# Broadcasting the stabiliser rows by TensorE instead of by DMA, a half-height second product, and an earlier wait for split weights

**Trace summary.** One profiled execution on the slowest core, in us unless ns is written; L12 is line 12 of the kernel. 1 busy time (PEld: TensorE's weight loads), 2 busy tenths in 40 slices (PEclk: granted clock), 3 DMA queues, 4 the chain that ended last, 5 costly groups with the idle time before them and its releaser, 6 DMA issues.

```text
span 1608.1 us, 18797 instructions
## 1 busy us (share of the span) xinstructions
PE 1551.2 (96%) x7157; PEld 1280.5 (80%) x7157; DVE 801.1 (50%) x890; ACT 585.5 (36%) x783; POOL 209.4 (13%) x228
## 2 busy tenths in 40 slices
PE   7999999997999998999999999799999999999997
PEld 6888888885887886788888887688888877888876
DVE  3434434326366745543344233777888865433244
ACT  5222222223465413422222223466666633222222
POOL 4555455103110002000000000100000000000001
PEclk9999999998899998999999999799999999999999
DMA  5544444231142231322322322022122232332321
GB/s 173 157 143 150 137 151 149 94 101 53 53 115 73 79 105 53 105 87 95 104 92 92 105 104 78 27 79 77 54 78 64 67 105 82 102 105 79 103 79 53
DMA packets 136071, 152.91 MB, mean 95 GB/s; under 512 B 3248, under 2 KB 123180, under 8 KB 136028
## 3 DMA queue, kind: packets, MB, share of 16 engines
q1 hardware_dynamic: 131580, 137.40, 27.1%
q0 software_dynamic: 4304, 14.88, 3.3%
q10 hardware_dynamic: 144, 0.04, 0.0%
HBM read 150.08 MB, written 2.23 MB: 95 GB/s over the span
## 4 chain that ended last, share of the span: by engine, by line
PE 62%; DVE 2%; POOL 1%; ACT 1%; issue 1%; POOLq 0%; ACTq 0%; DVEq 0%
PE ps L1572 19%; PE ps L1574 19%; PE ps L1573 19%; PE ps L1849 1%; POOL xT L530 1%; PE ps L1859 1%; PE ps L1832 1%; PE ps L1858 1%; PE ps L1831 1%; DVE acc L1048 1%; PE ps L1636 0%; POOL xT L585 0%; PE ps L1768 0%; DVE tt L1067 0%; PE ps L1833 0%
## 5 line engine op out<-in xcount | busy, mean ns | idle before, releaser
L1572 PE MATMUL ps<-ah,wh 128*128 128x512 f32 x1504 | 601.3, 400 | 15.9 <-DVE al L1040 9.3
L1574 PE MATMUL ps<-ah,wl 128*128 128x512 f32 x1504 | 590.1, 392 | 0.0
L1573 PE MATMUL ps<-al,wh 128*128 128x512 f32 x1504 | 589.3, 392 | 0.0
L1007 DVE TENSOR_TENSOR wl<-raw,wh 128x2048 fp32r<-128x2048 f32 x94 | 215.3, 2290 | 402.6 <-ACT wh L602 402.3
L602 ACT ACTIVATE wh<-raw 128x2048 fp32r<-128x2048 f32 x94 | 179.9, 1914 | 482.2 <-PE ps L1574 482.2
L1572 PEld LDWEIGHTS ps<-ah,wh 128*128 128x128 f32 x1504 | 285.5, 190 | 73.3 <-issue 11.6
L1574 PEld LDWEIGHTS ps<-ah,wl 128*128 128x128 f32 x1504 | 284.4, 189 | 60.5
L1573 PEld LDWEIGHTS ps<-al,wh 128*128 128x128 f32 x1504 | 285.0, 190 | 55.5
L1572 PE MATMUL ps<-rh,wh 128*128 128x512 f32 x352 | 136.9, 389 | 0.0
L1573 PE MATMUL ps<-rl,wh 128*128 128x512 f32 x352 | 136.9, 389 | 0.0
L1574 PE MATMUL ps<-rh,wl 128*128 128x512 f32 x352 | 136.9, 389 | 0.0
(11 more groups left out here) (284 smaller groups left out, 1690.4 us busy)
## 6 DMA issues: line engine op xcount, KB each, us to landing
raw<-in_w_ffn_in SPq DMA_DIRECT2D x43, 1024.0 KB, 5.1
raw<-in_w_ffn_out SPq DMA_DIRECT2D x22, 1024.0 KB, 4.8
raw<-in_w_in SPq DMA_DIRECT2D x36, 512.0 KB, 4.8
raw<-in_w_in SPq DMA_DIRECT2D x14, 1024.0 KB, 5.9
ada_raw<-in_w_ada POOLq DMA_DIRECT2D x24, 512.0 KB, 4.6
raw<-in_w_mix_in SPq DMA_DIRECT2D x10, 1024.0 KB, 5.3
raw<-in_w_mix_out SPq DMA_DIRECT2D x4, 1024.0 KB, 4.9
raw<-in_w_branch_a SPq DMA_DIRECT2D x4, 1024.0 KB, 4.9
```

What stands on the lines that cost most here:

```text
L1007: nc.vector.tensor_tensor(wl[n % 2][:], raw[n % 2][:], wh[n % 2][:].bitcast(fp32), ALU.subtract).then_inc(lo_done, 1)
L1572: nc.tensor.matmul(bank, w[0], m[0], start=start, stop=False)
L1573: nc.tensor.matmul(bank, w[0], m[1], start=False, stop=False)
L1574: return nc.tensor.matmul(bank, w[1], m[0], start=False, stop=stop)
```

**Starting point.**

| | us |
|---|---|
| median of 3 runs | 1612.52 |
| lowest, highest | 1609.75, 1613.63 |
| the profiled execution, its own time | 1609.75 |
| its span in the profile | 1608.1 |
| PE busy | 1551.2 (96%) |
| PEld (weight load) busy | 1280.5 (80%) |
| DVE busy | 801.1 (50%) |
| ACT busy | 585.5 (36%) |
| POOL busy | 209.4 (13%) |
| q0, the queue of GpSimd's transfers, share of 16 engines | 3.3% |

**Task.**

```python
def mixer(xn, w_in, ...):
    bg, cg, hc, q, k, v, o, ig, fg = jnp.split(xn @ w_in, split_points, axis=-1)
...
    h_fwd = mlstm_chunkwise(qh, kh, vh, li[0], lf[0])
    h_bwd = flip(mlstm_chunkwise(flip(qh), flip(kh), flip(vh), flip(li[1]), flip(lf[1])))
...
def mlstm_chunkwise(q, k, v, li, lf):
...
    m_t = jnp.maximum(m_inter, m_intra)
    P = jnp.exp(D - m_t[..., None]) * jnp.einsum('bhctk,bhcsk->bhcts', q, k)
...
    h = numer / jnp.maximum(jnp.abs(denom), jnp.exp(-m_t))[..., None]
...
def stick_breaking_attention(q, k, v):
    for i in range(S // BLOCK_Q):
...
        z = jnp.einsum('bhqd,bhkd->bhqk', qb, kb).astype(jnp.float32) * SB_SCALE
        suffix = lax.cumsum(log_1m_beta, axis=3, reverse=True) - log_1m_beta
        w = jnp.where(mask, jnp.exp(jax.nn.log_sigmoid(z) + suffix), 0.0)
        outs.append(jnp.einsum('bhqk,bhkd->bhqd', w.astype(vb.dtype), vb))
```

**Change tried.** Four parts. The DMA round trip of `mrow` is taken out, and eight steps `bc` are put into the lists instead: TensorE multiplies a one-hot matrix (a column of the identity, spread to 128 columns) with `mrow`, and ScalarE copies the product to `Mb`; `bc` takes its turn in the two shared banks. `ql` has one half instead of two, and the second matmul of `S` takes 64 rows of both operands instead of 128; the setting to zero and the waits for it go. In `in_slot` the wait for the low weights (`lo_done`) comes ahead of the steps of the first chunk, it came behind them. In attention the waits for the emptied banks (`ve_done`, `zs_done`) come ahead of the slot, they came behind the steps of its first chunk.

```diff
--- before.py
+++ after.py
@@ -65,15 +65,15 @@
 MIXER = [(0, "qk", {0: [("gates",), ("ada", 0)], 1: [("ada", 1)], 2: [("ada", 2)], 3: [("ada", 3)], 4: [("ada", 4), ("sums",)],
                     5: [("ada", 5)], 6: [("ada", 6), ("spread",)], 7: [("ada", 7), ("rows", 0)]}),
          (0, "v", {3: [("rows", 1)]}),
-         (0, "cg", {1: [("S", 0, 0, 0), ("S", 0, 0, 1)], 2: [("S", 0, 0, 2), ("S", 0, 0, 3), ("rows", 2)],
-                    5: [("cols",)], 6: [("prep", 0, 0, 0)],
+         (0, "cg", {1: [("S", 0, 0, 0), ("S", 0, 0, 1)], 2: [("S", 0, 0, 2), ("S", 0, 0, 3), ("rows", 2)], 3: [("bc", 0, 0)],
+                    4: [("bc", 0, 1)], 5: [("cols",), ("bc", 0, 2)], 6: [("bc", 0, 3), ("prep", 0, 0, 0)],
                     7: [("vt", 0, 0), ("vt", 0, 1), ("prep", 0, 0, 1), ("weigh", 0, 0, 0)]}),
          (0, "o", {0: [("weigh", 0, 0, 1)], 2: [("mm", 0, 0, 0), ("div", 0, 0, 0)], 3: [("S", 0, 1, 0)],
                    4: [("mm", 0, 0, 1), ("S", 0, 1, 1), ("div", 0, 0, 1)], 5: [("S", 0, 1, 2), ("prep", 0, 1, 0)], 6: [("S", 0, 1, 3)],
                    7: [("prep", 0, 1, 1), ("weigh", 0, 1, 0)]}),
          (1, "qk", {0: [("weigh", 0, 1, 1)], 2: [("mm", 0, 1, 0), ("div", 0, 1, 0)], 4: [("mm", 0, 1, 1), ("div", 0, 1, 1)],
-                    5: [("hn", 0, 0)], 6: [("hn", 0, 1)]}),
-         (1, "v", {0: [("hx", 0, 0), ("hx", 0, 1)], 5: [("S", 1, 0, 0), ("S", 1, 0, 1)],
+                    5: [("bc", 1, 0), ("hn", 0, 0)], 6: [("bc", 1, 1), ("hn", 0, 1)], 7: [("bc", 1, 2)]}),
+         (1, "v", {0: [("bc", 1, 3), ("hx", 0, 0), ("hx", 0, 1)], 5: [("S", 1, 0, 0), ("S", 1, 0, 1)],
                    6: [("S", 1, 0, 2), ("hy", 0, 0), ("prep", 1, 0, 0)],
                    7: [("S", 1, 0, 3), ("hy", 0, 1), ("prep", 1, 0, 1)]}),
          (0, "hc", {0: [("weigh", 1, 0, 0), ("weigh", 1, 0, 1)], 1: [("hz", 0, 0), ("hz", 0, 1)], 2: [("vt", 1, 0), ("vt", 1, 1)],
@@ -89,7 +89,7 @@
 for _, _, during in MIXER:
     for k in sorted(during):
         for step in during[k]:
-            if step[0] in ("S", "cols", "vt", "hy"):
+            if step[0] in ("S", "cols", "bc", "vt", "hy"):
                 WORK[step] = len(WORK) + 1
 MIX_OUT = (0, 2, 3, 1)
 MIX_READ = {entry[:2]: n + 1 for n, entry in enumerate(MIXER)}
@@ -207,9 +207,8 @@
             gap = sb("gap", [P, 48], where=phase)
             qS = sb("qS", [P, T], where=phase)
             kS = sb("kS", [P, T], where=phase)
+            ql = sb("ql", [P, T], f32r, where=phase)
             cgS = sb("cgS", [P, 2, T], where=phase)
-            with ExitStack() as inner:
-                ql = sb("ql", [P, 2, T], f32r, where=inner)
             ct = sb("ct", [P, 2, T], where=phase)
             sgo = sb("sgo", [P, HEADS, T], where=phase)
             hs = sb("hs", [P, 2, T], where=phase)
@@ -283,12 +282,9 @@
         gpad, gw_hi, gw_lo, gate_mm = sem("gpad"), sem("gw_hi"), sem("gw_lo"), sem("gate_mm")
         edges = sem("edges")
         z_done, abs_done, ln_done, rows_done, erow_done = sem("z_done"), sem("abs_done"), sem("ln_done"), sem("rows_done"), sem("erow_done")
-        mrow_done = sem("mrow_done")
         wk_mm, wk_free = sem("wk_mm"), sem("wk_free")
         pf_done, so_done = sem("pf_done"), sem("so_done")
         zr_done, qk_hi, qk_lo = sem("zr_done"), sem("qk_hi"), sem("qk_lo")
-        row_out = sem("row_out")
-        row_in = [sem(f"row_in{u}") for u in range(4)]
         dg_done, E_done, p_ready = sem("dg_done"), sem("E_done"), sem("p_ready")
         u_mm, h_done, hr_done, hsr_done, hn_done = sem("u_mm"), sem("h_done"), sem("hr_done"), sem("hsr_done"), sem("hn_done")
         y_done = sem("y_done")
@@ -380,7 +376,6 @@
 
             return hid[:, j, :]
 
-        spare = nc.dram_tensor("spare", (64, T), fp32, kind="Internal").ap()
         block = ctx.enter_context(nc.Block())
 
 
@@ -553,21 +548,10 @@
             add_residual(1, 1)
 
             pool.wait_ge(slot_used, S_MIX)
-            nc.gpsimd.memset(ql[:].bitcast(fp32), 0.0)
             nc.gpsimd.memset(vS[:, :, :, P:P + 1], 1.0)
             nc.gpsimd.memset(ux[:, :, 0:1], 0.0)
             nc.gpsimd.memset(ux[:, :, T + 1:T + 2], 0.0).then_inc(edges, 1)
             add_squares(2)
-
-            pool.wait_ge(mrow_done, 1)
-            pool.dma_start(spare[:, :], mrow[:, :]).then_inc(row_out, 16)
-            pool.wait_ge(row_out, 16)
-            for p in range(2):
-                for u in range(4):
-                    if p:
-                        pool.wait_ge(E_done, u + 1)
-                    row = 32 * (u % 2) + 2 * p + u // 2
-                    pool.dma_start(Mb[:, u, :], spare[row:row + 1, :].partition_broadcast(P)).then_inc(row_in[u], 16)
             add_residual(3, 2)
 
 
@@ -741,6 +725,9 @@
                     nc.scalar.activation(erow[:], erow[:], ACT.Exp).then_inc(erow_done, 1)
                 elif kind == "cols":
                     from_work(("cols",), cT[:], lambda s: s.rearrange("p (w b r) -> p w b r", b=TB, r=64))
+                elif kind == "bc":
+                    act.wait_ge(p_ready, 4 * step[0])
+                    from_work((kind, *step), Mb[:, step[1], :])
                 elif kind == "S":
                     act.wait_ge(p_ready, 4 * step[0] + 2 * step[1])
                     from_work((kind, *step), Sx[:, step[2], :])
@@ -753,7 +740,6 @@
                     if u >= 2:
                         act.wait_ge(u_mm, u - 1)
                     act.wait_ge(dg_done, u + 1)
-                    act.wait_ge(wk_free, WORK[("cols",)])
                     for b in range(TB):
                         bias = cT[:, 0, b, row:row + 1]
                         t0, t1 = ((b + 1) * P, T) if d == 0 else (0, b * P)
@@ -1193,8 +1179,7 @@
                     chain.link(nc.vector.tensor_tensor_scan(brow[r, ::-1], frow[r, ::-1], zeros_r, 0.0, ALU.add, ALU.add))
                     chain.link(nc.vector.tensor_tensor(crow, zrow[0:64, :], brow, ALU.subtract))
                     nc.vector.tensor_tensor_scan(mrow[f, :], crow[f, :], crow[f, :], NEG, ALU.max, ALU.max)
-                    nc.vector.tensor_tensor_scan(mrow[r, ::-1], crow[r, ::-1], crow[r, ::-1], NEG, ALU.max, ALU.max).then_inc(mrow_done, 1)
-                    dve.wait_ge(mrow_done, 1)
+                    chain.link(nc.vector.tensor_tensor_scan(mrow[r, ::-1], crow[r, ::-1], crow[r, ::-1], NEG, ALU.max, ALU.max))
 
                     chain.link(nc.vector.scalar_tensor_tensor(erow[:], brow, -1.0, mrow[:], ALU.mult, ALU.subtract))
                     nc.vector.tensor_scalar(erow[:], erow[:], 88.0, None, ALU.min).then_inc(rows_done, 1)
@@ -1202,7 +1187,7 @@
 
                     p, h, d = step
                     u = 4 * p + 2 * h + d
-                    dve.wait_ge(row_in[2 * h + d], 16 * (p + 1))
+                    dve.wait_ge(wk_free, WORK["bc", p, 2 * h + d])
                     dve.wait_ge(E_done, u)
                     mask = (maskF, maskB)[d]
                     nc.vector.scalar_tensor_tensor(dg, Mb[:, 2 * h + d, :].rearrange("p (b t) -> p b t", t=P), -1.0,
@@ -1263,7 +1248,6 @@
 
                     p = step[0]
                     dve.wait_ge(*evacuated[p, "hc"])
-                    dve.wait_ge(wk_free, WORK["S", 1, 1, TB - 1])
                     for tap in (1, 0, 2):
                         for c in range(2):
                             w = pcol("conv_w", 4 * tap + 2 * p + c)
@@ -1296,11 +1280,10 @@
                     nc.vector.scalar_tensor_tensor(qS[:], ps[:, b, :], ZSCALE, rstd[:], ALU.mult, ALU.mult).then_inc(pf_done, 1)
                     lo(S_MIX + n + 2)
                     dve.wait_ge(qk_hi, p + 1)
-                    dve.wait_ge(edges, 1)
                     for h in range(2):
                         own, other = HALF[h], HALF[1 - h]
                         nc.vector.tensor_tensor(k2m[other, h, :], kS[own, :], k2m[own, h, :].bitcast(fp32), ALU.subtract)
-                        last = nc.vector.tensor_tensor(ql[own, h, :], qS[own, :], q2m[own, h, :].bitcast(fp32), ALU.subtract)
+                        last = nc.vector.tensor_tensor(ql[own, :], qS[own, :], q2m[own, h, :].bitcast(fp32), ALU.subtract)
                     last.then_inc(qk_lo, 1)
                 elif what == "v":
                     if p:
@@ -1573,18 +1556,15 @@
                 nc.tensor.matmul(bank, w[0], m[1], start=False, stop=False)
                 return nc.tensor.matmul(bank, w[1], m[0], start=False, stop=stop)
 
-            def in_slot(n, i, banks, moving, steps=None, ready=None, each=2, halves=False, free=None):
-
+            def in_slot(n, i, banks, moving, steps=None, ready=None, each=2, halves=False):
+
+                if not halves:
+                    pe.wait_ge(lo_done, i * each + (n + 1))
                 for j, k in enumerate(ORDER):
+                    if halves and j in (0, 3):
+                        pe.wait_ge((lo_first, lo_done)[j // 3], 1)
                     if steps:
                         steps(j)
-                    if halves and j in (0, 3):
```

(25 more changed lines are left out.)

**Forecast.** TensorE, busy 96% of the span, was taken to set the end. Mixer +7.3 us, with attention's 8.9 and 0.3, made +16.5 us on 1612.5, so 1629.0 us, range 1622 to 1634.

**Outcome.** Run time went up by 1.3%.

The kernel after took 1634.14 us (median, 1630.73 to 1635.83), the kernel before 1613.08 us beside it: ratio 1.0132, interval 1.0108 to 1.0155, so 17.4 to 25.0 us slower. Forecast were 1629.0 us, 1622 to 1634: the right direction, the time 0.14 us above the range and 4.6 us of the 21.1 us not foreseen.

What follows compares the result with a forecast made beforehand.

Steps and rivals of the forecast that it cites:

- That TensorE's stream sets the end: Whole kernel: TensorE, busy 96% of the span, sets the time; the removed DMA was waited for only ahead of prep.
- The 64-row second product keeps its 512 columns and its price: Mixer, second product of S: cut to 64 rows, it keeps its 512 columns and costs the same as before.
- The price of a broadcast: Mixer: each of eight fp32 products of 512 columns adds 0.85 us to TensorE, 6.8 us for eight.
- The waits of the mixer: Mixer: first broadcast waits 2.8 us for its rows; 0.7 us (transposes) and 1.6 us (weighted E) come back.
- The stall for the low weights: Attention: steps ahead of a slot's first chunk wait for wl at seven slot ends, 1.27 us each, 8.9 us.
- The wait for the emptied banks: Attention: the wait for zs before the other slot is nearly met already, +0.3 us for eight.

**Why the prediction was right in direction and too small.**

The main cause of the slowdown is time added to TensorE, which was 96% busy, in two places of like size. Attention grew by 13.3 us because TensorE now waits for the low weights ahead of work that doesn't need them: with only the waits moved the kernel took 1.0091 times as long (1626.03 us), and attention 13.4 us more. The mixer grew by 12.6 us, by eight fp32 broadcasts of the running maxima and by matmuls of 64 rows between matmuls of 128: the broadcasts alone made the kernel 9.8 us slower (ratio 1.0061), the half-height product alone 5.3 us (1.0033).

**That TensorE's stream sets the end: right.** What was added to its stream lengthened the kernel. That TensorE never waited for the DMA transfers which the broadcasts replace holds for the direct wait alone: in the trace of before, VectorE waited 0.68 us for a transfer, and TensorE 1.77 us for the decay matrix E at the end of that chain. Of what that wait gave back, at most 0.7 us is the transfers' doing.

**"The 64-row second product keeps its 512 columns and its price": this step failed, and it is the largest miss.** The second matmul of each q.k product of the mixer (a step S of two matmuls) was priced by its columns alone. It costs 0.23 us among its own kind, but at each change between 64 and 128 rows the next weight load starts only with its own product instead of during the matmul before it, which costs some 0.2 us. An S step went from 0.45 to 0.87 us, sixteen of them 6.4 us by the timelines; with the 64-row product done three times in a row the step was 1.33 us, so two more cost only 0.46. The Trainium skill, page "TensorEngine Tiling (Array Packing)", section Key Properties, says that changing the tiling mode, not just the tile, drains TensorE. Read as covering a matmul of 64 rows between matmuls of 128, the rule agrees with the trace, and the price here is 0.2 us a change.

**The price of a broadcast: right for full height, too low for this one.** Predicted were 0.85 us from another fp32 product's passes; padded to 128 rows a broadcast adds 0.87 us. With 64 rows it adds 1.26 us, again by the two changes of height; one of the eight follows transposes of 64 rows and is cheaper. That is 9.7 us for eight instead of 6.8.

**The waits of the mixer: nearly right one by one, but not together.** A wait of 2.8 us for the rows of the first broadcast was predicted, and with the broadcasts alone it was 2.7. In the whole change it was 1.16 us (2.42 us that the first broadcast adds, less 1.26), since the four S steps ahead of it had become 1.6 us longer and filled it. The wait of the gate transposes (0.7) vanished as predicted, that for the weighted decay matrix E gave 2.0 instead of 1.6, and one not thought of gave 1.5: TensorE reached the second group of S steps late enough that the low parts of q were nearly ready (two waits of 2.2 us in all became 0.7). Together: 9.7 + 6.4 + 1.2 - 0.7 - 2.0 - 1.5 - 0.4 (small rest) = 12.7 us, where 12.6 were measured and 7.3 predicted.

**The stall for the low weights: right in place and count, each 0.24 us short.** Seven stalls of 1.27 us were predicted, 8.9 in all. Seven came, at 1.51 us each (1.56 the last), 10.6 in all. The 1.27 us ran from the start of q.k, the first small work of an attention round, to the end of the low weights, and that much held. Left out were the 0.13 us (0.21 in the last round) between that end and TensorE's start, and 0.1 us for restarting its pipeline. The idle time in brackets, 1.24 us, isn't the price either: it counts from the modelled end of a matmul, which lies 0.16 us behind the point where the next could have started.

**The wait for the emptied banks: judged nearly met, +0.3 us for eight; it gave 2.7 in seven.** The eighth stood ahead of its slot already. With these waits alone moved attention took 1.2 us more, the transposes of the attention weights starting 0.37 instead of 0.23 us behind their matmul. Beside the stall of the other wait it was some 0.62 us in six rounds, for a reason that no run shows. The two sums, 10.6 and 2.7, are the 13.3 us of attention.

**What hid part of the miss: luck, in part by the clock.** The stages show 25.9 us in the mixer and attention where 16.5 were forecast, so the working was 9.4 us short; by the medians, 21.1 us apart (17.4 to 25.0), it was only 4.6. That the time fell so near the range is not the merit of the forecast. In the pair of profiles 4.7 us lie ahead of the mixer's first S, by the granted clock: 48.0 us at 0.83 before, 43.3 at 0.95 after. This is not the change: a kernel whose mixer is that of before had 44.9 us at 0.90, and the kernel with the waits alone moved, which runs the same stream there as the kernel after, 49.6 at 0.82. Without it the profiles would differ by 26.4 us instead of 21.7. The kernel before has two waits of 1.8 us in the mixer, for E and for the low q, which the kernel after hasn't. Over all the profiles there are eight such waits, and behind four of them came 3.4 us at the lower clock, some 1.6 us lost each time; the profile of before happens to have none. Other executions of before may lose more than the profiled one there, but how much of the gap between 25.9 and 21.1 this explains is not shown.

**What to carry to other kernels.**

Put a wait directly ahead of the instruction that needs what it waits for: small work that stood ahead of it is free cover, 1.5 us a turn here. Don't cut the rows of one matmul between full ones to save work: rows save no time, and both changes of height cost; pad with zeros (0.87 instead of 1.26 us for a broadcast). Price an added wait by the distance between starts and not by the idle time in brackets, and expect waits to fill each other when parts of a change stand behind one another.

**What the runs showed of the hardware that I had not expected.**

- A change between 64-row and 128-row matmuls costs about 0.2 us each way; inside a run of equal height the weight loads overlap again. In the timelines it is idle time put down to "issue", ahead of the weight load.
- An fp32 product of 64 rows and 512 columns adds 1.26 us to a stream of 128-row matmuls, of 128 rows 0.87 us.
- With the broadcasts alone, the 2.7 us wait was followed by matmuls 0.43 us apart instead of 0.23 for 3.4 us (granted clock 0.51 from 443 to 446 us): it had fallen to the lower level, 1.2 GHz. With the broadcasts of full height it fell behind the same wait. Behind waits of 1.8 us it fell in four cases of eight, and after the whole change's 1.1 us wait it did not.
